# A third engine for the expert sums: GpSimd adds 20 of a tile's 128 gathered rows

### What is the reference?

```python
def peer_block(t, w_q, key1, key2, down, up):
    ...                                   # scores, top-16 of 16 x 16 pairs: expert (T, 8, 16), best_s
    gate = jax.nn.softmax(best_s, axis=-1)
    u = jnp.take(down, expert, axis=0)
    act = jax.nn.gelu(jnp.einsum('thed,td->the', u, t), approximate=False)
    vv = jnp.take(up, expert, axis=0)
    return jnp.einsum('the,thed->td', gate * act, vv)
```

### What was edited?

Slots get a third home. In the marks up to 8 every second slot goes to GpSimd, up to 25 every fourth, up to 28 every third, from there to 47 none, and after that every fourth, without the last 12 slots: 20 of a tile's 128. For such a slot ScalarE multiplies the `up` row by its coefficient in place, in the ring, and GpSimd copies or adds it into a tile `sum_pool` of 128 x 1,024, just before it issues the gather 11 slots later. At the tile's end VectorE adds `sum_pool` to `x2`, one link more. `sum_pool` takes the room of the kept weight block 23, which is now streamed for each tile. Several semaphores are merged.

```diff
-END_LINKS = 4
+END_LINKS = 5
...
-W_KEPT = (15, 19, 23)
+W_KEPT = (15, 19)
...
+POOL_SHARE = ((8, 2), (25, 4), (28, 3), (47, 0), (END, 4))
+POOL_AHEAD = 1
...
+    of_pool = 0
     for s in range(SLOTS):
+        placed = next(m for m, n in enumerate(upto) if n > s)
+        every = next(n for last, n in POOL_SHARE if placed <= last)
+        of_pool += 1
+        if every and of_pool >= every and s < SLOTS - RING:
+            pool.append(s)
+            of_pool = 0
+            continue
         mark = min(next(m for m, n in enumerate(upto) if n > s) + ADD_LAG, END)
         owed += share[mark]
...
+            def add_gpsimd(pool, t, s):
+
+                n, r = on_pool(t).index(s), (t * SLOTS + s) % RING
+                pool.wait_ge(scaled.sem, scaled.due(t, n + 1))
+                if n == 0 and t:
+                    pool.wait_ge(pool_read.sem, pool_read.due(t - 1, 1))
+                if n:
+                    pool.wait_ge(pool_used.sem, pool_used.due(t, n))
+                    ins = pool.tensor_tensor(sum_pool[:, :], sum_pool[:, :], up[:, r, :], ALU.add)
+                else:
+                    ins = pool.tensor_copy(sum_pool[:, :], up[:, r, :])
+                ins.then_inc(pool_used.sem, 1)
+
             def experts_gpsimd(pool, t):
...
                 for s in range(SLOTS):
                     g = t * SLOTS + s
+                    u, due = divmod(g - RING + POOL_AHEAD, SLOTS)
+                    if u >= 0 and due in on_pool(u):
+                        add_gpsimd(pool, u, due)
                     if g >= RING:
...
                     for s in slots:
+                        if s in on_pool(t):
+                            r = (t * SLOTS + s) % RING
+                            act.wait_ge(coefs.sem, coefs.due(t, s + 1))
+                            act.activation(up[:, r, :], up[:, r, :], ACT.Copy, scale=coef[:, s:s + 1])\
+                               .then_inc(scaled.sem, 1)
                         if s in on_pe(t):
...
                     dve.wait_ge(dve_used.sem, dve_used.due(t, len(on_vector(t)) + VECTOR_CREDIT))
+                    dve.wait_ge(pool_used.sem, pool_used.due(t, len(on_pool(t))))
+                    link.hold(dve.tensor_tensor(x2[:, :], x2[:, :], sum_pool[:, :], ALU.add), pool_read)
```

More of the change, by code:

```diff
@@ L133, in prepare @@
         proj_done = signal("proj_done")
-        act_evac = signal("act_evac")
-        dve_evac = signal("dve_evac")
+        evacuated = signal("evacuated")
         zeroed = signal("zeroed")
@@ L176, in _ @@
                 sp.dma_start(dst, src).then_inc(later_loaded.sem, 16)
-            sp.wait_ge(act_evac.sem, 3)
-            sp.wait_ge(dve_evac.sem, 3)
+            sp.wait_ge(evacuated.sem, PGROUPS)
             sp.dma_start(out[P + SEQ:P + TOKENS, 0:P_RWKV], p_sample).then_inc(stored.sem, 16)
@@ L208, in _ @@
                     if evacuations(j - 2, 0):
-                        ins.then_inc(act_evac.sem, 1)
+                        ins.then_inc(evacuated.sem, 1)
         @block.vector
@@ L232, in _ @@
                     if evacuations(j - 2, 1):
-                        ins.then_inc(dve_evac.sem, 1)
+                        ins.then_inc(evacuated.sem, 1)
         @block.tensor
@@ L307, in stage_tables @@
     assert done == SLOTS
-    vector, owed = [], 0.0
+    vector, pool, owed = [], [], 0.0
+    of_pool = 0
     for s in range(SLOTS):
+        placed = next(m for m, n in enumerate(upto) if n > s)
[5 more added lines that the diff above has]
+            continue
         mark = min(next(m for m, n in enumerate(upto) if n > s) + ADD_LAG, END)
@@ L314, in stage_tables @@
             owed -= 1.0
-    return upto, vector, [s for s in range(SLOTS) if s not in vector]
+    return upto, vector, [s for s in range(SLOTS) if s not in vector and s not in pool], pool
 TABLES = (stage_tables(FIRST, 1), stage_tables(STAGES, BEGIN))
-slots_upto, on_vector, on_pe = ((lambda t, n=n: TABLES[min(t, 1)][n]) for n in range(3))
+slots_upto, on_vector, on_pe, on_pool = ((lambda t, n=n: TABLES[min(t, 1)][n]) for n in range(4))
 class Experts:
@@ L543, in mix_and_route @@
         consts = flag("mix_consts")
-        copied = flag("copied")
+        out_stored = flag("out_stored")
         ones_ready = flag("ones_ready")
-        late_consts = flag("late_consts")
         tile_end = flag("mix_tile_end", 3, 4)
@@ L593, in mix_and_route @@
         s_loaded = flag("s_loaded")
-        s_stored = flag("s_stored")
         gn_var = flag("gn_var")
@@ L633, in mix_and_route @@
         route_link = flag("route_dve_link", ROUTE_LINKS)
-        passed = flag("dve_passed")
+        passed = flag("wait_passed")
         handed = flag("handed")
         row_in = [flag(f"row_in{r}", 16) for r in range(RING)]
-        row_free = flag("row_free")
         dotted = flag("dotted", SLOTS)
@@ L643, in mix_and_route @@
         pe_used = flag("pe_used", len(on_pe(1)), len(on_pe(0)))
+        pool_used = flag("pool_used", len(on_pool(1)), len(on_pool(0)))
+        pool_read = flag("pool_read")
+        scaled = flag("scaled", len(on_pool(1)), len(on_pool(0)))
         dve_used = flag("dve_used", len(on_vector(1)), len(on_vector(0)))
@@ L1553, in _ @@
                 for dst, src in copies:
-                    sp.dma_start(dst, src).then_inc(copied.sem, 16)
+                    sp.dma_start(dst, src).then_inc(out_stored.sem, 16)
                 queries_sync(sp, 0, m, SEQ)
@@ L1559, in _ @@
                         sp.dma_start(A["wkvT_sample"][b, o], m["S"](b)[o * HD:(o + 1) * HD, :, :])\
-                          .then_inc(s_stored.sem, 16)
+                          .then_inc(out_stored.sem, 16)
                 route_sync(sp, 0, SEQ)
@@ L1564, in _ @@
                 rows_sync(sp, 0)
-                sp.wait_ge(s_stored.sem, 32 * SAMPLES)
-                sp.wait_ge(copied.sem, 16 * len(copies))
+                sp.wait_ge(out_stored.sem, 32 * SAMPLES + 16 * len(copies))
             @block.scalar
@@ L1606, in mix_and_route @@
             coef = sb2("coef", [P, SLOTS])
+            sum_pool = sb2("sum_pool", [P, D])
             diag = sb2("diag", [P, DIAGS, P])
@@ L1618, in store_y @@
                 sp.dma_start(A["y"][bass.ds(t * P, P), :], x2_of(t)).then_inc(y_stored.sem, 16)
+            def add_gpsimd(pool, t, s):
[9 more added lines that the diff above has]
+                ins.then_inc(pool_used.sem, 1)
             def experts_gpsimd(pool, t):
-                pool.wait_ge(handed.sem, handed.due(t, 1)).then_inc(row_free.sem, 1)
+                pool.wait_ge(handed.sem, handed.due(t, 1)).then_inc(passed.sem, 1)
                 for s in range(SLOTS):
                     g = t * SLOTS + s
+                    u, due = divmod(g - RING + POOL_AHEAD, SLOTS)
+                    if u >= 0 and due in on_pool(u):
+                        add_gpsimd(pool, u, due)
                     if g >= RING:
                         u, old = divmod(g - RING, SLOTS)
-                        used, on, credit = \
-                            (dve_used, on_vector(u), VECTOR_CREDIT) if old in on_vector(u) else (pe_used, on_pe(u), DIAGS)
-                        pool.wait_ge(used.sem, used.due(u, on.index(old) + 1 + credit)).then_inc(row_free.sem, 1)
+                        used, on, credit = (
+                            (dve_used, on_vector(u), VECTOR_CREDIT) if old in on_vector(u) else
+                            (pool_used, on_pool(u), 0) if old in on_pool(u) else (pe_used, on_pe(u), DIAGS))
+                        pool.wait_ge(used.sem, used.due(u, on.index(old) + 1 + credit)).then_inc(passed.sem, 1)
                     pool.indirect_dma_start(rows[:, g % RING, :], None, A["experts"],
@@ L1631, in experts_gpsimd @@
                         .then_inc(row_in[g % RING].sem, 16)
+                if t == T:
+                    for s in range(SLOTS - RING + POOL_AHEAD, SLOTS):
+                        if s in on_pool(t):
+                            add_gpsimd(pool, t, s)
             def experts_scalar(act, t):
@@ L1723, in _ @@
             def _(sp):
-                sp.dma_start(rc[:, :], A["rc"][0]).then_inc(late_consts.sem, 16)
-                sp.wait_ge(late_consts.sem, 16)
+                sp.dma_start(rc[:, :], A["rc"][0]).then_inc(consts.sem, 16)
+                sp.wait_ge(consts.sem, 48)
                 sp.sem_inc(tile_end.sem, 1)
@@ L1745, in _ @@
                     sp.dma_start(A["wkvT_prompt"][o], S[o * HD:(o + 1) * HD, :, :])\
-                      .then_inc(s_stored.sem, 16)
+                      .then_inc(out_stored.sem, 16)
                 sp.wait_ge(y_stored.sem, 16 * (T + 1))
-                sp.wait_ge(s_stored.sem, 32 * (SAMPLES + 1))
-                sp.wait_ge(copied.sem, 16 * 8)
+                sp.wait_ge(out_stored.sem, 32 * (SAMPLES + 1) + 16 * 8)
             @block.gpsimd
```

### What did one profiled run look like?

The page is one execution under the profiler, slowest core; times in us unless marked ns, Lnnn a source line. Parts: engine busy times, 40 slices in busy tenths (PEclk is TensorE's granted clock), DMA queues, the critical chain, the costliest instruction groups (busy, mean ns, idle before and its releaser), DMA issues.

```text
span 3802.1 us, 42729 instructions
## 1 busy us (share of the span) xinstructions
PE 2950.5 (78%) x13748; PEld 1709.4 (45%) x13748; DVE 2844.4 (75%) x5871; ACT 1259.3 (33%) x3875; POOL 1538.0 (40%) x1323
## 2 busy tenths in 40 slices
PE   7999989777877887787778776877786768776546
PEld 4655636354543454354526452635263526352112
DVE  2121448789869987998798879887988798789785
ACT  2212133334422442343234324332433243423223
POOL 1333124434443443344344433543344344435554
PEclk9999988898888888888898888879988898888779
DMA  8323459999999999999999999999999999999998
GB/s 267 105 97 137 167 209 425 421 424 376 414 425 424 370 408 425 407 388 411 424 401 381 424 425 384 394 426 422 386 383 426 421 367 409 426 424 381 427 427 370
DMA packets 239124, 1409.31 MB, mean 371 GB/s; under 512 B 27427, under 2 KB 52771, under 8 KB 91430
## 3 DMA queue, kind: packets, MB, share of 16 engines
q0 software_dynamic: 170784, 1223.91, 77.7%
q1 hardware_dynamic: 57046, 164.97, 11.3%
q10 hardware_dynamic: 11072, 17.70, 1.4%
HBM read 1373.56 MB, written 34.17 MB: 370 GB/s over the span
## 4 chain that ended last, share of the span: by engine, by line
DVE 30%; PE 23%; DMA 20%; issue 7%; ACT 4%; POOL 2%; DVEq 0%; POOLq 0%; PEldq 0%; ACTq 0%
DMA ex_rows<-experts,mx_expert 18%; DVE ex_rows L1684 12%; PE mx_ps L1670 9%; DVE mx_acc L1694 4%; DMA mx_ex<-w_out 2%; PE mx_ps L1072 2%; PE mx_ps L1037 2%; POOL ex_rows L1629 2%; PE mx_ps L1084 2%; PE mx_ps L1075 1%; DVE mx_pqb L1435 1%; DVE mx_fac L1436 1%; PE mx_ps L1313 1%; DVE mx_pqb L1433 1%; DVE mx_pqb L1375 1%
## 5 line engine op out<-in xcount | busy, mean ns | idle before, releaser
L1629 POOL DMA_INDIRECT ex_rows<-experts,mx_expert x1152 | 1405.7, 1220 | 1882.9 <-PE mx_ps L1670 1059.3
L1670 PE MATMUL mx_ps<-ex_rows,ex_diag 128*128 128x512 f32 x2572 | 1397.7, 686 | 445.4 <-ACT ex_diag L1650 437.1
L1684 DVE CUSTOM_DVE_ANT_0 ex_rows<-ex_rows,mx_acc 128x1024 f32<-128x1024 f32 x1152 | 1378.2, 1222 | 368.2 <-DMA ex_rows<-experts,mx_expert 347.2
L1670 PEld LDWEIGHTS mx_ps<-ex_rows,ex_diag 128*128 128x128 f32 x2572 | 517.6, 216 | 1168.7 <-issue 1161.6
L1640 ACT ACTIVATE ex_coef<-ex_coef 128x1 f32<-128x1 f32 x1152 | 219.0, 201 | 1786.1 <-DVE ex_coef L1684 1784.2
L1694 DVE SCALAR_TENSOR_TENSOR mx_acc<-ex_rows,ex_coef,mx_acc 128x1024 f32<-128x1024 f32 x509 | 653.1, 1283 | 49.0 <-ACT ex_coef L1643 34.7
L1493 PE MATMUL mx_ps<-pj_w,pj_hT 128*128 128x432 f32 x768 | 292.7, 540 | 5.5 <-ACT mx_acc L1506 4.7
L1643 ACT ACTIVATE ex_coef<-ex_coef,mx_gate 128x1 f32<-128x1 f32 x1152 | 283.1, 284 | 10.8
L1650 ACT ACTIVATE ex_diag<-cn_ident,ex_coef 128x128 f32<-128x128 f32 x643 | 242.5, 394 | 10.3
L1493 PEld LDWEIGHTS mx_ps<-pj_w,pj_hT 128*128 128x128 f32 x768 | 147.0, 195 | 137.8 <-issue 135.1
L1533 POOL TENSOR_TENSOR st_split<-mx_acc 128x432 f32<-128x432 f32 (+1 forms) x40 | 41.3, 1032 | 261.9 <-ACT mx_acc L1506 223.8
(11 more groups left out here) (324 smaller groups left out, 3636.9 us busy)
## 6 DMA issues: line engine op xcount, KB each, us to landing
mx_fac<-w_q SPq DMA_DIRECT2D x46, 512.0 KB, 13.8
mx_ex<-w_out SPq DMA_DIRECT2D x36, 512.0 KB, 9.8
mx_ex<-w_q SPq DMA_DIRECT2D x36, 512.0 KB, 20.4
ex_rows<-experts,mx_expert POOLq DMA_INDIRECT x1152, 14.8
proj_rows<-mx_acc ACTq DMA_DIRECT2D x48, 216.0 KB, 1.9
mx_p_cur<-w_q SPq DMA_DIRECT2D x19, 512.0 KB, 16.1
mx_xs<-w_q SPq DMA_DIRECT2D x19, 512.0 KB, 18.9
mx_fac<-w_out SPq DMA_DIRECT2D x18, 512.0 KB, 17.1
```

The lines of the kernel that those rows point to most:

```text
L1629: pool.indirect_dma_start(rows[:, g % RING, :], None, A["experts"], bass.IndirectOffsetOnAxis(expert[:, t % 2, s:s + 1], 0))\
L1670: last = pe.matmul(bank(6 + c), diag[:, diags.due(t, n) % DIAGS, :], up[:, r, c * 512:(c + 1) * 512], start=n == 0, stop=n == len(on_pe(t) ...
L1684: dve.tensor_tensor_reduce(out=down[:, r, :], in0=down[:, r, :], in1=tn[:, :], scale=1.0, scalar=0.0, op0=ALU.mult, op1=ALU.add, accum_out ...
```

### How long did it take before?

| | |
|---|---|
| time, median of 3 runs (lowest to highest) | 3796.66 us (3795.98 to 3803.21) |
| profiled execution, its span | 3803.87 us, 3802.1 us |
| busy: PE, DVE, ACT, POOL | 78%, 75%, 33%, 40% |
| software_dynamic queue (the gathers) | 1223.91 MB, 77.7% of the engines' span |
| HBM read, written | 1373.56 MB, 34.17 MB |
| mean granted TensorE clock | 0.881 |

### Faster or slower?

Slower: a run takes 3.9% more time than it did.

The changed kernel took 3951.24 us (median of 4 runs, 3942.99 to 3953.12) against 3799.93 us beside it: a ratio of 1.039, 95% interval 1.038 to 1.040, so 151 us slower. The profiled execution took 3952.48 us.

What follows compares the result with a forecast made beforehand. The prediction took DMA bandwidth to bound the kernel from the first gather on, except one stretch per tile bound by VectorE or TensorE. 3796.7 less 40 us of relief plus 9 us for the weight block gave 3766 us, range 3715 to 3815.

Steps and rivals of the forecast that it cites:

- 40 us saved by relief: Slow stretch of each tile: taking adds from VectorE and matmuls from TensorE saves about 5 us a tile, 40 us over eight.
- 9 us for a weight block: Streaming the dropped weight block: seven more transfers of 0.52 MB net, 1.2 us each, about 9 us of saturated DMA.
- Fits into its idle time: GpSimd beside its gathers of 1220 ns: 20 adds of about 2.4 us fit into its idle time.
- the estimate for one add: GpSimd: a 1024-wide add should take about 2.4 us, since its 432-wide sum took 1032 ns.
- the prediction's strongest rival: GpSimd's adds and waits precede its gathers and compete with VectorE, which gains nothing: about 3849 us; slower had 0.25.
- its 43 us: Rival's loss if two of the 20 adds per tile leave the DMA engines idle for their 2.4 us.
- the slow stretch of each tile: Three windows between 1600 and 1680 us where VectorE or TensorE sets the pace; 11.4 us of transfer lost a tile.
- 3.6 adds, 4.6 us: About 24 slots in 60 us, a quarter to GpSimd, six tenths of them from VectorE: 4.6 us saved a tile.
- TensorE's relief: Slow stretch: matmuls of 686 ns, four a slot, taken off TensorE; with VectorE's 4.6 us, about 5 us a tile.
- The queue: Part of the rival: GpSimd's adds and waits stand ahead of its gathers, in order, delaying them; 43 us.

### Why was the prediction wrong?

**The main cause: GpSimd's reads stop VectorE.** The prediction gave 3766 us, that is, 40 us saved by relief less 9 us for a weight block, and let GpSimd's 20 adds a tile run in its idle time at no cost. The kernel took 3951 us, 151 us more than before. When GpSimd was kept busy for nearly as long at the same places by writes of zeros alone (449 us for 464), the kernel took 3843 us: 108 of the 151 us hang on the fact that its adds read SBUF. In the changed kernel a dot product of VectorE, two inputs in SBUF, that begins during an add of GpSimd ends about 1.08 us after the add does; 113 dots do so and take 2835 ns in the mean instead of 1222. With the dot replaced by a sum with one input, 144 began during an add and took 1212 ns, and the change then cost 71 us instead of 151. GpSimd's adds, when they come second, wait for VectorE in the same way: 120 of them took 2700 ns in the mean, where the others took 2360 ns.

The Trainium skill states this in "SBUF — State Buffer", § Who interferes with whom: an instruction of VectorE with two SBUF inputs contends with one of GpSimd that reads SBUF, not with one that only writes it, and whichever comes second blocks fully. The traces agree on all of it: 1222 to 2835 ns against reads, 1221 ns against writes, 1212 ns with one input, and 2360 to 2700 ns for GpSimd's adds that come second.

**"Fits into its idle time" was the step that failed.** GpSimd was idle for 60% of the span before, and the estimate for one add (about 2.4 us) was fair: its shortest took 2.34 us, the mean 2.59 us. But an engine's idle time says nothing about what its work does to others. The trace of the kernel before had the collision in it, in its first part (start us, length us):

```profile
272.94 0.69 DVE L941 TENSOR_TENSOR mx_y<-mx_y,cn_bc 128x512 f32<-128x512 f32 x1
...
273.61 1.09 POOL L1533 TENSOR_TENSOR st_split<-mx_acc 128x432 f32<-128x432 f32 x1 [8.21 <-ACT mx_acc L1506]
...
273.67 1.59 DVE L942 TENSOR_TENSOR mx_y<-mx_y,cn_bc 128x512 f32<-128x512 f32 x1
```

Beside the 432-wide sum of GpSimd from which the prediction took the length of an add, a 512-wide add of VectorE took 1.59 us instead of 0.69 and ended 0.56 us after the sum. In the changed kernel the collision cost VectorE 192 us on its dots (1152 x 167 ns) and 30 us on the adds left to it (428 x 69 ns), more than the 104 us (81 adds x 1.283 us) that it was spared. That GpSimd and VectorE compete stood only in the prediction's strongest rival, without a price; its 43 us were for delayed gathers. That rival had the right side; 3849 us was far short.

**The relief was worth nothing, not 40 us.** With the 20 slots a tile left out of the sum altogether, unscaled and unadded, and three weight blocks kept, the kernel took 3798.8 us, a ratio of 0.9997 (0.9988 to 1.0006). The prediction took VectorE's 19 busy us of 20, and TensorE's 20 of 20, for what holds the transfers up in the slow stretch of each tile, and counted 3.6 adds, 4.6 us, to be taken from VectorE in 60 us of it. In the 40 us that it pointed to for VectorE, from 1600 to 1640 us, VectorE was busy for 38.4 us but made only three adds, 3.8 us; the rest were 16 dots (18.8 us) and work of the next tile, which the change leaves where it is. With the slots left out VectorE was still busy for 19.32 and 19.69 us of 20 there. TensorE was relieved, with 16.54 us for 20.00 in the window where it had been busy throughout, and the transfers got no faster (322 GB/s for 344). In the one wait of that stretch that was followed back, a gather stood 15.6 us for TensorE's adds, which stood in its program behind 9.3 us of waiting for the next tile's recurrence and 5.65 us of its matmuls; ScalarE, which makes what TensorE waited for, had stood behind five dots of VectorE. No add of VectorE stands in that chain. TensorE's relief also came out smaller than its count: of the matmuls with the gathered rows 16% went (2160 for 2572), their busy time fell by 9% (1397.7 to 1270.0 us), while the mean granted clock fell from 0.881 to 0.847 and a matmul's mean rose from 686 to 737 ns. Which of the waits of that stretch would have to go to gain time, and whether VectorE's dots are among them, wasn't tried.

**The queue was a true cost, but a small one.** With GpSimd's work cut to almost nothing and all else of the change in place, the kernel took 3823 us, 20 us less than with the writes of zeros. That is what about 2.4 us ahead of a gather cost, 184 times.

**The weight block was right.** Streaming it for each tile, alone, gave a ratio of 1.002 (1.001 to 1.003), 8 us; the prediction had 9 us.

The sum by ratios to the kernel before: relief 0.0%, weight block 0.2%, GpSimd's time in its queue 0.5%, its reads 2.9%, the last two good to about 0.2% either way. Some 0.4% (about 16 us, as uncertain) is left over, which leaves ScalarE's wide scaling, GpSimd's waits for it (141 us ahead of gathers when its own work was cut to almost nothing) and one more add at each tile's end. These three were not told apart.

### What carries over to other kernels?

Before work moves to an idle engine, look at what its instructions share with those that run beside them. Here a GpSimd add that reads SBUF was paid for by each instruction of VectorE with two inputs in SBUF that started during it, up to the rest of the add; work that only writes did not hold up VectorE's dots, nor did the adds hold up sums with one input, though they did hold up a cast. Before a busy engine is relieved, look at which of its instructions fill the stretch that is slow: of VectorE's 38.4 busy us in 40 of it, all its adds together were 3.8. And before relief is priced, cut the work out with nothing put in its place: that run shows the most it can bring.

### What did the runs show of the hardware that was not expected?

- Few dots are held up, and they wait rather than run slower: the median dot stayed at 1222 ns, 106 of 1152 took over 1300 ns and the longest 3965 ns, and those that began during a GpSimd add ended a median 1.08 us behind it. The mean of a group hides this; the minimum, median and maximum show it at once.
- A cast on VectorE (128x128, one input), which took 226 ns before, had a median of 2222 ns in the changed kernel, 786 ns where GpSimd wrote zeros instead of adding, and 227 ns where its work was cut to almost nothing. Eight of the nine casts beside the writes began during one and ended about 0.08 us after it. So this one instruction was held up by writes too, unlike the dots.
- With the dots replaced by one-input sums in the kernel before, GpSimd's gather instructions shrank from a mean of 1220 ns to 1057 ns. Whether the second input or the row of products that the dot writes makes the difference was not tried.
